# A state scan in two levels, and the index rotation moved to another engine

### What does this kernel compute?

```python
z = x @ w_in; u, q, k, v, iq, ik, iw, gates = split(z)
q, k, iq, ik = rope(q), rope(k), rope(iq), rope(ik)        # first 16 of 64 dims of each head
# S5: complex diagonal recurrence over tokens
h[t] = abar * h[t-1] + B u[t];  y = Re(C h) + d * u;  ssm = val * sigmoid(gate), (val, gate) = gelu(y) @ w_glu
# sparse attention: index scores choose 256 keys for each query
score = sum_h relu(iq_h . ik / 8) * iw_h;  sel = top_k(score, 256)
attn = softmax(q . k[sel] / 8) @ v[sel]
x = LN1(ALPHA * x + (g_ssm * ssm + g_attn * attn @ w_attn_proj) @ w_out)
x = LN2(ALPHA * x + moe(x))                                # 64 experts, 6 for each token
```

### What does the change do?

The scan of the prompt's 128 chunks becomes eight runs of 16 chunks: fifteen steps over all eight runs side by side, seven small steps that carry the ends of the runs, and seven corrections of 15 chunks each with powers 1 to 15 of the operator. VectorE makes the powers 2 to 16 (`a8k`). The index rotation moves from GpSimd to VectorE (`rope_index`), block i+1 ahead of the scores of block i. The rounds between the scores are taken out; the budget of a GLU step goes from 8.6 to 9, that of the QKV stage from 84 to 92. VectorE waits for the end of the scan before the sample block's scores, because the scratch `scr` lies where its scores go.

```diff
@@ -78,6 +78,8 @@
 MASK_W = sum(keys(j)[1] for j in range(NT))
 TOK_CHUNKS = [(0, 384), (384, 384), (768, 320)]
 CHOOSING = list(range(2, NT))
+RUN = 16
+NRUN = NJ // RUN
 
 
 class Banks:
@@ -152,6 +154,8 @@
         xin = [at(32928 + i * DM, DM) for i in range(NT - 1)] + [at(45216, DM)]
         kpad = at(41120, NG, 15, GC)[0:GC]
         cst = at(14848, 2, 2, P)
+        a8k = at(14336, RUN, 2, 2, GP)
+        scr = at(13312, 1024)
         u64 = at(32000, DS)
 
         w_i = at(32928, DK, 584)
@@ -1091,18 +1095,45 @@
             pool.wait_ge(s("b_ready"), GP)
             pool.wait_ge(s("s5_operators"), 1)
             step(pool.tensor_copy(hp[:, NJ + 1, :, :], par[:, 2:4, :]))
-            to_scan = list(range(NJ + 1, HC - 1)) + list(range(NJ))
-
-            def scan(n):
-
-                for j in to_scan[:n]:
-                    hn = hp[:, j + 1, :, :]
-                    step(tt(sct[:], a8[:], hp[:, j, :, :].unsqueeze(1).broadcast_to([P, 2, 2, GP]), ALU.mult))
-                    step(tt(hn, hn, sct[:, :, 0, :], ALU.add))
-                    step(tt(hn, hn, sct[:, :, 1, :], ALU.add))
-                    if j in (NJ - 1, HC - 2):
-                        pool.memset(carry[:], 0.0).then_inc(s("state_ready"), 1)
-                del to_scan[:n]
+
+            for j in range(NJ + 1, HC - 1):
+                hn = hp[:, j + 1, :, :]
+                step(tt(sct[:], a8[:], hp[:, j, :, :].unsqueeze(1).broadcast_to([P, 2, 2, GP]), ALU.mult))
+                step(tt(hn, hn, sct[:, :, 0, :], ALU.add))
+                step(tt(hn, hn, sct[:, :, 1, :], ALU.add))
+            pool.memset(carry[:], 0.0).then_inc(s("state_ready"), 1)
+
+            pool.wait_ge(s("scan_powers"), 1)
+            pool.wait_ge(s("k_ready"), 8)
+            runs = hp[:, 1:1 + NJ, :, :].rearrange("p (s k) a g -> p s k a g", k=RUN)
+            ends = runs[:, :, RUN - 1, :, :].rearrange("p s a g -> p s (a g)")
+
+            for k in range(1, RUN):
+                prod = scr[:, 0:NRUN * 4 * GP].rearrange("p (s o i g) -> p s o i g", s=NRUN, o=2, i=2)
+                prev = runs[:, :, k - 1, :, :].rearrange("p s a g -> p s (a g)")
+                step(tt(prod.rearrange("p s o i g -> p s o (i g)"),
+                        a8[:].rearrange("p o i g -> p o (i g)").unsqueeze(1).broadcast_to([P, NRUN, 2, 2 * GP]),
+                        prev.unsqueeze(2).broadcast_to([P, NRUN, 2, 2 * GP]), ALU.mult))
+                hn = runs[:, :, k, :, :]
+                step(tt(hn, hn, prod[:, :, :, 0, :], ALU.add))
+                step(tt(hn, hn, prod[:, :, :, 1, :], ALU.add))
+
+            for n in range(1, NRUN):
+                hn = runs[:, n, RUN - 1, :, :]
+                step(tt(sct[:], a8k[:, RUN - 1, :, :, :],
+                        runs[:, n - 1, RUN - 1, :, :].unsqueeze(1).broadcast_to([P, 2, 2, GP]), ALU.mult))
+                step(tt(hn, hn, sct[:, :, 0, :], ALU.add))
+                step(tt(hn, hn, sct[:, :, 1, :], ALU.add))
+
+            for n in range(1, NRUN):
+                prod = scr[:, 0:(RUN - 1) * 4 * GP].rearrange("p (k o i g) -> p k o i g", o=2, i=2, g=GP)
+                step(tt(prod.rearrange("p k o i g -> p (k o) (i g)"),
+                        a8k[:, 0:RUN - 1, :, :, :].rearrange("p k o i g -> p (k o) (i g)"),
+                        ends[:, n - 1, :].unsqueeze(1).broadcast_to([P, (RUN - 1) * 2, 2 * GP]), ALU.mult))
+                hn = runs[:, n, 0:RUN - 1, :, :]
+                step(tt(hn, hn, prod[:, :, :, 0, :], ALU.add))
+                step(tt(hn, hn, prod[:, :, :, 1, :], ALU.add))
+            pool.memset(carry[:], 0.0).then_inc(s("state_ready"), 1)
 
 
             def rotate(z, r, i, h0, nh):
@@ -1120,14 +1151,6 @@
                 step(tt(hi, tmp[2], tmp[3], ALU.add))
 
             pool.wait_ge(s("rope_loaded"), 16)
-            scan(20)
-            for i in range(NT):
-                r = rows(i)
-                pool.wait_ge(s("zi_ready"), i + 1)
-                rotate(zi[0:r, i % 2, 0:576], r, i, 0, 9)
-                pool.tensor_copy(zi[0:r, i % 2, 576:640], zi[0:r, i % 2, 512:576]).then_inc(s("zi_roped"), 1)
-                scan((6, 6, 6, 6, 11, 13, 15, 18, HC)[i])
-
             m = 0
             for d in range(DK):
                 for c, (t0, n) in enumerate(TOK_CHUNKS):
@@ -1616,7 +1639,23 @@
             tt(v[0], w[0], c_[1], ALU.mult)
             step(tt(v[1], w[1], c_[0], ALU.mult))
             step(stt(ca[:, 1, :, :, :].rearrange("p g k c -> p (g k c)"), t1, -1.0, t2, ALU.mult, ALU.subtract))
-            dve.memset(cum[:], 0.0).then_inc(s("s5_operators"), 1)
+            step(dve.memset(cum[:], 0.0))
+            dve.tensor_copy(a8k[:, 0, :, :, :], a8[:]).then_inc(s("s5_operators"), 1)
+            dve.wait_ge(s("s5_operators"), 3)
+
+            for n in (1, 2, 4, 8):
+                xr, xi = a8k[:, 0:n, 0, 0, :], a8k[:, 0:n, 1, 0, :]
+                wr, wi = (a8k[:, n - 1:n, o, 0, :].broadcast_to([P, n, GP]) for o in (0, 1))
+                q = [v[:, 0:n * GP].rearrange("p (n g) -> p n g", n=n)
+                     for v in (t1, t2, t1[:, 1024:2048], t2[:, 1024:2048])]
+                tt(q[0], xr, wr, ALU.mult)
+                tt(q[1], xi, wi, ALU.mult)
+                tt(q[2], xr, wi, ALU.mult)
+                step(tt(q[3], xi, wr, ALU.mult))
+                tt(a8k[:, n:2 * n, 0, 0, :], q[0], q[1], ALU.subtract)
+                step(tt(a8k[:, n:2 * n, 1, 0, :], q[2], q[3], ALU.add))
+            dve.tensor_copy(a8k[:, 1:RUN, 1, 1, :], a8k[:, 1:RUN, 0, 0, :])
+            ts(a8k[:, 1:RUN, 0, 1, :], a8k[:, 1:RUN, 1, 0, :], -1.0, None, ALU.mult).then_inc(s("scan_powers"), 1)
 
             await_bank(dve, ("b", GP - 1))
             dve.memset(kpad[:, :, 0:7, :], 0.0)
@@ -1635,6 +1674,22 @@
                 e = MASK_AT[i] + keys(i)[1]
                 step(dve.memset(mk[0:64, e - 64:e], HID))
             mask_step = {0: steps[0], 1: steps[0]}
+
+            def rope_index(i):
+
+                r = rows(i)
+                dve.wait_ge(s("zi_ready"), i + 1)
+                v = zi[0:r, i % 2, 0:576].rearrange("p (h d) -> p h d", d=HD)
+                lo, hi = v[:, :, 0:8], v[:, :, 8:16]
+                cos = rope[0:r, i, 0, :].unsqueeze(1).broadcast_to([r, 9, 8])
+                sin = rope[0:r, i, 1, :].unsqueeze(1).broadcast_to([r, 9, 8])
+                tmp = [rtmp[0:r, q, 0:9, :] for q in range(4)]
+                for q, (x, w) in enumerate(((lo, cos), (hi, sin), (lo, sin), (hi, cos))):
+                    last = tt(tmp[q], x, w, ALU.mult)
+                step(last)
+                tt(lo, tmp[0], tmp[1], ALU.subtract)
+                step(tt(hi, tmp[2], tmp[3], ALU.add))
+                dve.tensor_copy(zi[0:r, i % 2, 576:640], zi[0:r, i % 2, 512:576]).then_inc(s("zi_roped"), 1)
 
             def add_scores(i):
 
@@ -1651,8 +1706,6 @@
                             dve.wait_ge(s("rel_used"), m)
                             ins = stt(o, x, w, o, ALU.mult, ALU.add)
                         ins.then_inc(s("rel_used"), 1)
-                    if 2 < i < 7:
-                        choose(0.8)
                 dve.wait_ge(s("rel_used"), m + 1)
                 if i < NT - 1:
 
@@ -1678,10 +1731,16 @@
                     owed[0] -= 2 * (n / 960 + 0.07)
 
 
-            CHOOSE_AFTER_SCORES, CHOOSE_GLU, CHOOSE_QKV, CHOOSE_GATES = 55, 8.6, 84, 7.3
+            CHOOSE_AFTER_SCORES, CHOOSE_GLU, CHOOSE_QKV, CHOOSE_GATES = 55, 9, 92, 7.3
             CHOOSE_ATTENTION = {5: 1, 6: 2.3, 7: 3.5}
+            dve.wait_ge(s("rope_loaded"), 16)
+            for i in range(CHOOSING[0] + 1):
+                rope_index(i)
             for i in CHOOSING:
+                if i + 1 < NT:
+                    rope_index(i + 1)
                 if i == NT - 1:
+                    dve.wait_ge(s("state_ready"), 2)
                     await_bank(dve, ("cik", 3))
                     dve.memset(zeros, 0.0).then_inc(s("zeros_ready"), 1)
                 add_scores(i)
```

### Where does the old version spend its time?

The page is one execution under the profiler, slowest core; times in us unless marked ns, Lnnn a source line. Parts: engine busy times, 40 slices in busy tenths (PEclk is TensorE's granted clock), DMA queues, the critical chain, the costliest instruction groups (busy, mean ns, idle before and its releaser), DMA issues.

```text
span 2234.1 us, 24260 instructions
## 1 busy us (share of the span) xinstructions
PE 2070.3 (93%) x8178; PEld 1165.8 (52%) x8178; DVE 1078.4 (48%) x2232; ACT 505.5 (23%) x1011; POOL 550.4 (25%) x964
## 2 busy tenths in 40 slices
PE   8999698999998999998999898999999999999990
PEld 6755265655564656556555454444444444444440
DVE  5205599999998578963145553111111111111115
ACT  2314442000023652022022200111111111111122
POOL 0088860100031000100032243122222222222224
PEclk9999899999998999998999999999999999999995
DMA  4160004101010002104412141799999999999995
GB/s 129 46 68 3 1 4 151 38 19 47 1 31 18 1 1 57 43 15 151 137 55 68 38 160 52 277 367 370 371 366 368 366 364 367 367 368 368 371 337 176
DMA packets 126739, 365.20 MB, mean 163 GB/s; under 512 B 30849, under 2 KB 78722, under 8 KB 108866
## 3 DMA queue, kind: packets, MB, share of 16 engines
q1 hardware_dynamic: 106066, 290.21, 35.0%
q0 software_dynamic: 20016, 72.88, 12.9%
q10 hardware_dynamic: 576, 1.05, 0.1%
HBM read 310.82 MB, written 53.04 MB: 163 GB/s over the span
## 4 chain that ended last, share of the span: by engine, by line
PE 60%; DVE 23%; POOL 6%; issue 6%; ACT 2%; DMA 2%; SPq 0%; POOLq 0%; DVEq 0%; ACTq 0%
PE psum L817 21%; PE psum L831 10%; DVE arena L1672 9%; DVE best L1671 8%; PE psum L683 8%; PE psum L701 6%; PE psum L809 3%; PE psum L754 3%; ACT arena L1241 2%; PE psum L618 2%; PE psum L637 2%; POOL sct L1100 2%; PE psum L604 2%; PE psum L745 2%; POOL arena L1102 2%
## 5 line engine op out<-in xcount | busy, mean ns | idle before, releaser
L1241 ACT ACTIVATE arena<-psum 128x256 f32<-128x256 f32 (+8 forms) x714 | 334.4, 500 | 1517.8 <-PE psum L817 445.3
L817 PE MATMUL psum<-arena 128*128 128x512 f32 x1088 | 480.4, 594 | 1.1 <-DVE arena L1953 1.1
L817 PEld LDWEIGHTS psum<-arena 128*128 128x128 f32 x1088 | 202.7, 191 | 230.6 <-issue 229.4
L545 PE MATMUL psum<-arena 128*128 128x384 f32 (+1 forms) x768 | 238.9, 472 | 13.9 <-DVE arena L1697 8.4
L1671 DVE MAX8 best<-arena 128x8 f32<-128x384 f32 (+6 forms) x224 | 246.6, 1101 | 6.1
L1958 DVE TENSOR_TENSOR arena<-arena,psum 128x256 f32<-128x256 f32 x68 | 28.6, 421 | 454.6 <-ACT arena L1241 454.6
L831 PE MATMUL psum<-arena 128*128 128x512 f32 x544 | 244.8, 593 | 0.5 <-ACT arena L1241 0.5
L1672 DVE MATCH_REPLACE8 arena<-best,arena 128x384 f32<-128x384 f32 (+6 forms) x224 | 242.8, 1084 | 0.0
L545 PEld LDWEIGHTS psum<-arena 128*128 128x128 f32 x768 | 145.6, 191 | 106.8 <-DVE arena L1697 15.8
L1200 POOL TENSOR_TENSOR carry<-ones 1x1 f32<-1x1 f32 x135 | 52.1, 386 | 568.2 <-DVE arena L1967 521.1
L683 PE MATMUL psum<-arena 128*128 128x384 f32 (+1 forms) x576 | 179.1, 474 | 5.8 <-DMA arena<-in_w_attn_proj 5.8
(11 more groups left out here) (249 smaller groups left out, 2351.2 us busy)
## 6 DMA issues: line engine op xcount, KB each, us to landing
arena<-in_w_exp_gu SPq DMA_DIRECT2D x69, 2048.0 KB, 8.8
arena<-in_w_exp_down SPq DMA_DIRECT2D x68, 1024.0 KB, 7.4
arena<-in_w_in SPq DMA_DIRECT2D x24, 512.0 KB, 4.5
arena<-in_x_prompt SPq DMA_DIRECT2D x10, 512.0 KB, 4.1
arena<-in_w_glu SPq DMA_DIRECT2D x16, 256.0 KB, 5.0
arena<-in_w_attn_proj SPq DMA_DIRECT2D x16, 256.0 KB, 4.6
arena<-in_w_out SPq DMA_DIRECT2D x1, 4096.0 KB, 13.0
x_d<-arena SPq DMA_DIRECT2D x8, 512.0 KB, 2.9
```

The costliest lines, as they stand in the source:

```text
L545: last = mm(psum[:, b, 0:n], wgs[:, d % 2, w0 + k, :], src[:, k, t0:t0 + n], start=k == 0, stop=k == nk - 1)
L817: last = mm(psum[:, 2, :], xgT[u][:, k, :], ewg[u][:, k, :], start=k == 0, stop=k == DK - 1)
L1241: return act.activation(dst, src, fn, **kw)
```

### What were the times without the change?

| | value |
|---|---|
| time, median of 3 | 2234.34 us (2234.02 to 2237.89) |
| the profiled execution: time, span | 2235.89 us, 2234.1 us |
| TensorE busy | 2070.3 us, 93% |
| VectorE busy | 1078.4 us, 48% |
| GpSimd busy | 550.4 us, 25% |
| ScalarE busy | 505.5 us, 23% |
| granted TensorE clock, mean | 0.962 of full |
| HBM traffic | 163 GB/s over the span |

### Faster or slower?

Slower: a run takes 0.63% more time than it did.

The kernel with the change took 2250.50 us (median of 4, 2247.04 to 2253.75), the kernel before beside it 2236.11 us. The ratio is 1.0063, with a 95% interval of 1.0044 to 1.0083: slower by about 14 us. The profiled execution took 2253.75 us, its span is 2251.9 us, against 2235.89 and 2234.1 before, so the two profiles differ by 17.8 us.

The account below looks back on a forecast made before the run. It took VectorE's work from the scores to attention's first mask as the bound, with TensorE waiting for it. Terms of -18, +7.5 and +14.5 us made +4 us: likeliest 2238.5 us, range 2231 to 2244.

Parts of the forecast that it names:

- The selection rounds: Between scores and attention's first mask: six prompt rounds add 7.5 us, 9 sample rounds instead of 6 add 14.5 us.
- No return later: Behind attention's start: three rounds taken out beside TensorE's gate matmuls, which ran without a gap, return nothing.
- The index stage: From index projections to the end of the scores: scores end 18 us earlier, near 289 us instead of 307.07.
- The scan itself: GpSimd's scan: about 95 us, or 115 beside a busy VectorE, done near 230, before VectorE asks at 260.
- TensorE's wait for block 8's rotation: In the index stage: block 8's rotation stands behind block 6's scores, so TensorE waits some 7 us for VectorE.
- The price of GpSimd's operations: GpSimd's scan: a 384-element operation took 954 ns, about 2.1 ns an element with some 0.25 us fixed.

### Why was the prediction wrong?

The main cause of the slowdown is the larger selection budget ahead of attention. VectorE works without a pause from the end of the index scores to attention's first mask, and TensorE waits for that mask (16.55 us with the change, 4.74 before); the change put nine sample rounds of 4.83 us there instead of six, and six prompt rounds of 1.25 us that had stood between the scores. This stretch grew from 403.6 to 425.6 us; of the 17.8 us between the two profiled executions, that is 22.0 us, against 2.1 us that the index stage gave back, 5.1 us less behind the mask, and 3.0 us more ahead of the index stage, where TensorE's first 64 matmuls took 30.62 us instead of 27.83. With the budgets of before and everything else of the change in place it was 406.3 us and the kernel took 2234.42 us, ratio 0.9981 to the kernel before, where the change as it stands has 1.0063. What the change should have paid that with, a shorter index stage, did not come, because the new scan's long GpSimd operations held up VectorE.

- **The selection rounds: right.** I forecast 7.5 + 14.5 = 22 us more between the scores and the mask; the profile shows 22.0. In four kernels with the new budgets the stretch is 425.6 or 425.7 us, whatever the index stage did. The run with the budgets of before checks the arithmetic again: six prompt rounds in and one sample round out make 7.5 - 4.8 = 2.7 us, and 406.3 - 403.6 = 2.7.
- **No return later: right.** The rounds taken out behind attention's start stood beside TensorE's gate matmuls, which took 124.11 us before and after.
- **The index stage: wrong, and this is the step that failed.** I forecast that the index scores would end 18 us earlier, near 289 us. They ended at 307.9, and counted from the first index projection the stage is 2.1 us shorter (191.1 to 189.0). I had counted what GpSimd's contention with VectorE would do to GpSimd's scan, and nothing of what it would do to VectorE. The scan itself was early enough (it ended at 216.9 us, where I had said near 230). But its operations of 256 to 960 elements take 0.7 to 2.5 us, and while one ran, a VectorE operation that reads two tensors from the on-chip memory mostly had to wait for its end: seven score operations took 13.17 us instead of 5.88, the four products of a rotation 3.36 instead of 0.66, and TensorE stood 10.68 us for block 5's rotation. With the scan's two big levels left out (which leaves the states wrong), the groups were back at 5.88 us and the stage took 169.9 us. With the old scan of 32- and 64-element operations, busy on GpSimd through the whole stage, they took 5.88 us too, the stage 166.1 us and the kernel 2228.56 us, ratio 0.9958. With the new scan cut into quarter-length operations on the same memory they took 5.90 us beside operations of 64 and 128 elements and up to 6.46 us beside those of up to 256; that scan ended only at 282 us, though, and VectorE's wait of 23.64 us for it made the stage 194.3 us. So it is the length of GpSimd's single operations, not the move of the rotation and not GpSimd's busy time, that ate the gain: 19 to 23 us. In the two runs without them the stage was 21 and 25 us shorter than before, so the 18 us were not too much for the move of the rotation itself; the forecast left out a wait of 3.79 us before block 0, which that move removed too.
- **TensorE's clock has a part in these 19 to 23 us.** With the change the granted clock was 0.68 of full from 201 to 217 us, around the end of the 10.68 us wait; with the old scan, and no such wait, it was 1.00 from 160 to 220 us. TensorE's busy time in the stage was 157.2 and 151.6 us for the same work. The windows of the two, busy time of each engine, then the clock:

```profile
201.00:217.00 16.00, 8.35 (x35) 4.44 (x35) 11.51 (x11) 4.73 (x9) 15.23 (x11) 0.68 0.02 3
```

```profile
160.00:220.00 60.00, 58.96 (x263) 32.04 (x262) 34.88 (x80) 29.65 (x72) 50.22 (x126) 1.00 0.01 3
```

- The two causes are of like size, and with either one taken away the kernel is back at the time before or below it: with the budgets of before 2234.42 us, and with the old scan in place of the new one 2228.56. That second kernel keeps the move of the rotation and drops the scan in two levels, so here the new scan did harm, and cutting its operations shorter did more (2260.37 us, ratio 1.0101). The old scan together with the budgets of before wasn't tried.
- **TensorE's wait for block 8's rotation: right in kind.** I gave 7 us, since block 8's rotation stands behind block 6's scores; it was 8.77, and 8.77 and 9.04 in the runs without the long operations.
- **The price of GpSimd's operations: a reading that did no harm.** I took 954 ns as the time of a 384-element operation, but it is a mean over operations of 384 and of 320 elements (998 and 864 ns), and 2.1 ns an element with 0.25 us fixed would make 1056. The changed kernel's 480 elements in 1.20 us and 960 in 2.21 give 2.1 ns and about 0.2 us fixed.
- **A term I didn't have.** From the first mask to the end the kernels with the change take 1516 to 1518.5 us, before 1523.5. In the sample's attention, some 3.5 us of that, the mean granted clock was 0.77 before and 0.87 or 0.88 in all five other profiles, for about the same work. What sets the clock's fall there was not tested; there is one profile of the kernel before, so this may be chance, as the 3.0 us ahead of the index stage are.

The Trainium skill's page "SBUF — State Buffer", section "Who interferes with whom", says that GpSimd and VectorE share one pair of memory ports under an exclusive lock that is held for a whole instruction, and that a VectorE instruction with two inputs in that memory contends with a GpSimd instruction that reads it. By that rule, long GpSimd operations delay each such VectorE operation by up to their own length, and short ones delay it little. This case's traces agree: 1.88 us for each score operation beside GpSimd operations starting 1.86 us apart, and beside the old scan's short operations 5.88 us for seven, the same as alone. So the engines of this kernel meet at the memory ports as well as at semaphores, and semaphores alone don't show such a wait.

### What carries over to other kernels?

Fewer and longer operations on GpSimd make its own work shorter, and can make VectorE's longer: before merging small GpSimd operations, look at what VectorE runs beside them, and count the new length as a wait on each of its two-input operations. The cure has a price of its own: a scan cut four times as fine ended at 282 instead of 217 us and was waited for. When two engines contend, price it on both sides; the trace of before shows only the side that lost there. When background work is spread by budgets, find the stretch in which the engine that does it is the one waited for: each round moved into it costs its full time, and each moved to where another engine is the limit is free.

### What did the runs show of the hardware?

- With both engines wanting to go on, GpSimd and VectorE took turns, one operation each. Beside GpSimd operations of 32 to 64 elements VectorE kept 5.88 us for seven score operations, and GpSimd paid: its 64-element product rose from 0.32 to as much as 0.85 us. Beside operations of 480 and 960 elements VectorE paid (13.17 us).
- Even the score operation with one tensor input was held. VectorE's timeline of the changed kernel, beside the corrections and after the scan:

```profile
185.22 2.04 DVE L1704 TENSOR_SCALAR arena<-arena,iws 128x512 f32<-128x512 f32 x1 [5.28 <-ACT arena L1264]
...
231.36 0.49 DVE L1704 TENSOR_SCALAR arena<-arena,iws 128x512 f32<-128x512 f32 x1 [5.61 <-ACT arena L1264]
```

- GpSimd's operations have a fixed part: a 96-element operation took 0.38 us, a 480-element one 1.20 us when nothing held it, which leaves an estimated 0.2 us that does not depend on the length, and some 0.08 us pass between two operations. Four times as many operations made the scan end at 282 instead of 217 us.
